# Four pieces of side work moved between the turns of a projection pipeline

## What was changed

- In qa's last turn the matmuls that copy the rotated keys to all partitions, and ScalarE's copies of them out of PSUM, move from p = 2 and 3 to p = 4 and 5.
- In hg's last turn ScalarE's exponential of the decay of head 0 moves from p = 12, where it stood in front of the copy of the turned probabilities (probs_t), to p = 13.
- The sigmoid of hg's last group leaves the end of hg for m1's first turn, p = 0, behind the split of that chunk's weights; the table load and the wait that followed it change accordingly, and ScalarE no longer waits for attn_x. VectorE's wait for that sigmoid moves from the start of m1 to the first reader, head_full.
- TensorE's wait for the last part of attn_x moves from in front of m1 to behind m1's first chunk.

```diff
-                    if p == 3:
+                    if p == 5:
                         act.wait_ge(S1["dup"], 2)
                         for b in range(4):
...
-                    if p == 12 and final:
+                    if p == 13 and final:
                         head_decay(0)
...
                 job(J["hg"], None, side, None, True)
-                gate_function(J["hg"].iters - 1, 3)
 
 
             if runs("m1"):
-                act.preload_act_table_set("natural_log_exp_and_others")
-                act.wait_ge(S1["lo"], 5)
-
                 def side(i, p, final):
+                    if is_first(i) and p == 0:
+                        gate_function(J["hg"].iters - 1, 3)
+                        act.preload_act_table_set("natural_log_exp_and_others")
                     head_side(i, p, is_first(i), False)
...
             def head_full(h):
 
+                dve.wait_ge(SH["act"], 12)
                 dve.wait_ge(SH["rs"], h + 1)
...
             if runs("m1"):
-                dve.wait_ge(SH["act"], 12)
                 dve.wait_ge(level_ld, 16)
...
-                    if p == 2:
+                    if p == 4:
 
                         pe.wait_ge(S1["kr"], 1)
                         for g in range(2):
...
             if runs("m1"):
-                pe.wait_ge(S1["lo"], 5)
-                job(J["m1"], lambda g: attn_x if g % 2 else X, None, head_side)
+                def side(i, p):
+                    if is_first(i) and p == 0:
+                        pe.wait_ge(S1["lo"], 5)
+                    head_side(i, p)
+                job(J["m1"], lambda g: attn_x if g % 2 else X, None, side)
```

## What the kernel has to compute

```python
h = rmsnorm(x, g_pre_mix[l]) * (1.0 + scale1) + shift1
proj = h @ w_in[l]
q_a, k_a, v_a, q_h, f_h, i_h, g_h, gate_a, gate_h = jnp.split(proj, splits, axis=-1)
...
y_a = sliding_window_attention(qa, ka, va, attn_sinks[l]) @ w_attn_proj[l]
o_h = hgrn2_recurrence(q_h, f_h, i_h, lb_table[l])
o_h = rmsnorm(o_h, hg_norm[l]).reshape(B, S, HG_V_WIDTH).astype(x.dtype)
y_h = (o_h * jax.nn.sigmoid(g_h)) @ w_hgrn_proj[l]
merged = jax.nn.sigmoid(gate_a) * y_a + jax.nn.sigmoid(gate_h) * y_h
...
# hgrn2_recurrence, per head
f = lb + (1.0 - lb) * jax.nn.sigmoid(f_raw); key = 1.0 - f; logf = jnp.log(f)
bc = jnp.cumsum(chunks(logf))                       # inside a chunk of 64
decay = jnp.where(causal, jnp.exp(bt[t] - bt[s]), 0.0)
```

## The kernel as it stood

| | before |
|---|---|
| median of 3 runs | 2715.49 us (2714.68 to 2716.55) |
| the profiled execution | 2715.57 us |
| its span | 2713.7 us |
| mean granted TensorE clock | 0.975 |
| TensorE matmuls busy | 2589.9 us (95%) |
| VectorE busy | 1822.2 us (67%) |
| ScalarE busy | 1317.3 us (49%) |
| DMA traffic | 550.70 MB, mean 203 GB/s |

### Profiler output for the unedited kernel

The page is one execution under the profiler, slowest core; times in us unless marked ns, Lnnn a source line. Parts: engine busy times, 40 slices in busy tenths (PEclk is TensorE's granted clock), DMA queues, the critical chain, the costliest instruction groups (busy, mean ns, idle before and its releaser), DMA issues.

```text
span 2713.7 us, 42005 instructions
## 1 busy us (share of the span) xinstructions
PE 2589.9 (95%) x15018; PEld 2247.2 (83%) x15018; DVE 1822.2 (67%) x2222; ACT 1317.3 (49%) x1701; POOL 31.0 (1%) x36
## 2 busy tenths in 40 slices
PE   4899989999997999999999989999999999999997
PEld 4778878888786888888888868888888888888886
DVE  6779997777777555676555555566577774477764
ACT  1435555566444444434444444555555554455542
POOL 0000000000000000000000000030000000000000
PEclk8699999999998999999999989999999999999999
DMA  9889984555684666798666545544555556555564
GB/s 375 314 281 317 314 270 139 162 156 155 203 271 123 185 185 185 231 305 262 186 186 186 182 143 162 177 151 148 171 162 185 185 186 202 187 172 185 188 203 134
DMA packets 491944, 550.70 MB, mean 203 GB/s; under 512 B 18776, under 2 KB 448864, under 8 KB 491840
## 3 DMA queue, kind: packets, MB, share of 16 engines
q1 hardware_dynamic: 489840, 542.10, 62.3%
q0 software_dynamic: 2000, 7.22, 0.9%
HBM read 547.14 MB, written 2.11 MB: 202 GB/s over the span
## 4 chain that ended last, share of the span: by engine, by line
PE 79%; DVE 9%; issue 5%; ACT 3%; DMA 2%; SPq 1%; DVEq 0%; ACTq 0%; POOL 0%
PE psg L1797 74%; PE pss L1797 5%; DVE w_lo L1168 2%; DVE gate_acc_mix L1149 2%; ACT w_hi L657 2%; DMA raw<-in_w_in 1%; SPq L521 1%; DMA stage<-in_w_ada 1%; DVE first_acc L1246 0%; DVE proj L1132 0%; DMA raw<-in_w_out 0%; DVE Pq L1376 0%; ACT X L738 0%; ACT sq L738 0%; DVE decay L1378 0%
## 5 line engine op out<-in xcount | busy, mean ns | idle before, releaser
L1797 PE MATMUL psg<-X,w_hi 128*128 128x512 f32 x4512 | 1607.9, 402 | 27.9 <-issue 14.7
L1168 DVE TENSOR_TENSOR w_lo<-raw,w_hi 128x1024 fp32r<-128x1024 f32 x832 | 1010.2, 1229 | 694.8 <-ACT w_hi L657 685.1
L657 ACT ACTIVATE w_hi<-raw 128x1024 fp32r<-128x1024 f32 x832 | 867.8, 1057 | 884.4 <-PE psg L1797 842.8
L1797 PE MATMUL psg<-X,w_lo 128*128 128x256 f32 x4512 | 1250.3, 282 | 0.0
L1797 PEld LDWEIGHTS psg<-X,w_hi 128*128 128x128 f32 x4512 | 848.2, 190 | 226.6 <-issue 19.1
L1797 PEld LDWEIGHTS psg<-X,w_lo 128*128 128x128 f32 x4512 | 860.2, 191 | 14.0 <-issue 1.4
L1797 PE MATMUL psg<-hid,w_hi 128*128 128x512 f32 x1664 | 584.7, 395 | 0.2 <-issue 0.2
L1797 PE MATMUL psg<-hid,w_lo 128*128 128x256 f32 x1664 | 458.1, 279 | 0.0
L1797 PEld LDWEIGHTS psg<-hid,w_hi 128*128 128x128 f32 x1664 | 309.5, 187 | 71.3 <-issue 0.6
L1797 PEld LDWEIGHTS psg<-hid,w_lo 128*128 128x128 f32 x1664 | 312.1, 188 | 3.9
L642 ACT ACTIVATE half<-psg 128x512 f32<-128x512 f32 x205 | 119.3, 582 | 10.3 <-PE psg L1797 10.1
(11 more groups left out here) (297 smaller groups left out, 1570.5 us busy)
## 6 DMA issues: line engine op xcount, KB each, us to landing
raw<-in_w_in SPq DMA_DIRECT2D x212, 512.0 KB, 4.5
raw<-in_w_ffn_in SPq DMA_DIRECT2D x176, 512.0 KB, 3.7
raw<-in_w_up SPq DMA_DIRECT2D x176, 512.0 KB, 5.0
raw<-in_w_ffn_out SPq DMA_DIRECT2D x88, 512.0 KB, 4.7
raw<-in_w_down SPq DMA_DIRECT2D x88, 512.0 KB, 3.5
gate_w_mix<-in_w_ada SPq DMA_DIRECT2D x160, 256.0 KB, 5.4
stage<-in_w_ada SPq DMA_DIRECT2D x64, 512.0 KB, 10.6
raw<-in_w_out SPq DMA_DIRECT2D x64, 512.0 KB, 3.5
```

Source lines behind the costliest of these rows:

```text
L657: nc.scalar.activation(w_hi[:, half_slot(j, p), :, :], raw[:, slot_of(j, p), :, :], ACT.Copy).then_inc(hi_ready, 1)
L1168: nc.vector.tensor_tensor(w_lo[:, hs, :, :], raw[:, slot_of(j, p), :, :], w_hi[:, hs, :, :].bitcast(F32), ALU.subtract).then_inc(raw_used, 1)
L1797: return nc.tensor.matmul(out_, l, r_, start=start, stop=stop)
```

## A guess before measuring

TensorE, nearly always busy in qa, hg and m1, was taken to pace the stages behind. 7.5 us from qa plus 1 us at the end of hg gave 8.5 us, so 2707 us, between 2702 and 2712.

## On the chip

Run time stayed within half a per cent, down by 0.33%.

| | before | after |
|---|---|---|
| median of 5 runs | 2715.49 us (2712.36 to 2716.66) | 2705.48 us (2703.74 to 2705.91) |
| span of the profiled execution | 2713.7 us | 2701.8 us |
| mean granted TensorE clock | 0.975 | 0.979 |
| TensorE matmuls busy | 2589.9 us | 2581.0 us |

The ratio of the times is 0.9967, with a 95% interval of 0.9956 to 0.9978: 9.0 us less, between 6.0 and 11.9 us. The kernel became faster by about a third of a per cent, for the forecast of 2707 us.

A forecast was written before the change was run, and what follows sets the result against it.

The forecast's parts named there:

- Wait and clock, 8.7 us: qa's last turn: moving the key copies saves the 4.4 us wait, 2.5 us for the next chunk and 1.8 us for the copies.
- the copies' term: Key copies in qa: 1.8 us saved, as the stretch of 3.57 us no longer runs at the low clock.
- What comes through, 7.5 us: Of qa's 8.7 us, 7.5 us kept, as VectorE and the transfers follow less closely; all of it reaches the end.
- The end of hg, 1 us: hg's last turn into m1: head 0's last product comes about 3.6 us sooner, low clock costs about 2.5 us; 1 us left.
- the clock's loss: Work behind TensorE's wait for head 0's products in m1 runs at a low clock, costing about 2.5 us.
- m1's first chunk and the long wait: Start of m1: the first chunk runs early, near 394 us, then TensorE stands some 11 us at head 0's products.
- Order on ScalarE: End of hg: the probs_t copy no longer stands behind the decay's exponential, so TensorE loses its 5.6 us wait.
- The last sigmoid: Moved to m1: with two table loads of 1.28 us each it falls into the wait for products and costs nothing.
- The way to the other side: Transfers, full until 163 us, swallow qa's gain and m1's longer stand keeps the clock low some 9 us: 2717 us.
- The other half of that way: Start of m1: the longer stand keeps the clock low for some 9 us instead of 5.

## Looking back

### Why the prediction was right, and which term was small

The prediction gave 2707 us, 8.5 us less than before; measured were 2705.48 us against 2715.49 us, a ratio of 0.9967 (0.9956 to 0.9978).

**The main cause is the place of the key copies.** TensorE stood 4.4 us for the rotated keys in qa, and the matmuls behind that wait ran at 1.2 GHz. With the copies two chunks later both vanish: from VectorE's last add for the rotated keys to its first product for the rotated queries it takes 27.4 us instead of 35.5 us, 8.0 us less. It is 27.3 to 27.7 us in all five traces with the copies moved, and 35.5 and 35.6 us in the two with them in their old place (a third, in which the wait was filled with work, is told below). With that part of the change alone the kernel took 2707.62 us beside 2714.17 us, 6.8 us less (3.8 to 9.5); with everything but that part, 2711.16 us, 3.3 us less (0.5 to 5.7).

- *Wait and clock, 8.7 us.* The prediction added the wait of 4.4 us, 2.5 us for a chunk of 5.34 us at the low clock and 1.8 us for the copies. With TensorE kept busy through the wait in the kernel before, by matmuls of constants, the clock stayed up, the chunk took 2.90 us, and the copies with the short matmuls beside them took 1.8 to 2.1 us instead of 3.57 us. So the copies' term was 1.5 to 1.8 us, and the sum 8.3 to 8.6 us. That filling ran 1.6 us past the keys, so only 2.3 us of the some 4 us that the clock gave back reached the rotated queries (33.2 us), and its one timed execution (2715.26 us) was no faster than the kernel before.
- *What comes through, 7.5 us.* The prediction held back about a microsecond because VectorE and the transfers would not follow. The trace shows it: VectorE's work in qa comes 7.6 us sooner, as it had been idle for 7.56 us before and is now busy through. Both are counted from the keys' last add. The first weights of hg then come 8.0 us sooner, as their transfer took 5.70 us and not 6.11 us. The gain passes unchanged through hg, with 159.4 us from the first to the last rotated query in both traces.
- *The end of hg, 1 us.* This is the term that was mis-sized; between the two profiled executions it measured 2.5 us. The path was right: the copy of the turned probabilities no longer waits for the exponential, TensorE's 5.6 us wait goes, VectorE's idle time of 3.58 us goes, and r_c, the last of head 0's products, comes 3.7 us sooner behind the last rotated query. But the prediction took the whole of the clock's loss from 3.6 us. It overlooked that before, when r_c was ready, TensorE was still 0.74 us short of finishing a chunk at that same low clock (5.28 us). So the product matmuls can start 4.3 us sooner. And the loss was 1.9 us, not 2.5: those matmuls took 4.52 us instead of 2.65 us. 4.3 less 1.9 is 2.5 us, with rounding. Other traces give the spread: m1's second chunk starts 61.4 us behind the last rotated query with the whole change and 61.3 us with all but the key copies; in three traces with the end of hg as before it starts 63.8, 64.0 and 65.1 us behind it. The differences among the three go with the time that the clock stayed low behind the old 5.6 us wait: the chunk behind it took 4.23, 4.32 and 5.02 us.
- *m1's first chunk and the long wait.* That TensorE would stand some 11 us at head 0's products was right (11.7 us). Running that chunk early buys nothing, as VectorE's products decide when m1 goes on. With the wait for attn_x put back in front of the chunk, m1's second chunk came 0.7 us sooner: the chunk then took the low clock on itself, mostly in the shadow of VectorE (it ended 0.95 us behind r_c), and the product matmuls ran in 3.0 us. With TensorE kept busy through the wait instead they took 2.65 us, and the second chunk came 1.5 us sooner than with the change. Both were executed once, in 2707.13 us and 2702.54 us, which is too few to tell such steps from the kernel's time; they rest on the traces.
- *Order on ScalarE.* With the exponential back in front of the copy, the second chunk of m1 started 63.8 us behind the last rotated query, as before the change, although the clock happened to come back sooner there and brought r_c 1.7 us sooner. So in this trace the exchange carries all that this place saves.
- *The last sigmoid* was said to fall into the new wait and cost nothing. It doesn't fall into it: ScalarE stood 8.86 us for VectorE's proj and began the first table load only at 399.29 us, when TensorE's wait was over. The sigmoid runs at 400.59 us between two table loads, while TensorE works on the products, and the next split of weights behind it waits for TensorE 3.62 us, so no cost shows. It was not tried alone. The Trainium skill, "ScalarE: Activation LUTs", section "What ACT_TABLE_LOAD costs", states about 1283 ns for the load itself; the traces agree, with 1.28 us for each.
- *The way to the other side*, transfers that swallow the gain in qa: they stayed full to 165 us (1.07 of the engines' time, as measured), and TensorE waited for none of them directly. What it waits for the rotated queries, 1.5 us against 1.2 us before, hangs through ScalarE and VectorE on the transfer of hg's first weights (5.70 us). The other half of that way, a clock that stays low for longer, did come: the granted clock was low from about 392.3 to 402.5 us, some 10 us. But TensorE had only the 4.5 us of product matmuls to do in it, so it cost 1.9 us.

Of the 11.9 us between the two profiled spans, 8.0 lie in qa, 2.5 at the end of hg and 1.1 ahead of the change, where nothing was changed; 0.3 us are spread behind. The 1.1 us ahead of the change are part of why the spans differ by more than the medians do (10.0 us).

### What to carry to other kernels

Price a wait of TensorE as the wait plus what the low clock behind it costs: here 4.4 us of waiting cost 8.3 to 8.6 us, of which 8.0 us reached the next job. When another engine's chain ends the wait, starting work early in front of it saved nothing here: it moved the idle time to just before the critical work, which then ran at the low clock. Work left there that can take the slow clock in the shadow of the other engine was worth 0.7 us, and an array kept busy 1.5 us, in one trace each; a filling that runs on too long gives part of it back. And look in an in-order engine's queue for a long operation that itself waits (the exponential for its input) in front of a short one that TensorE needs; exchange them where the long one's reader is later.

### What the runs showed of the hardware

- Behind the same wait of 5.6 us for probs_t, the same work ran low for different lengths in different executions: the chunk behind it took 4.23 us in the trace of before, 4.32 us with only the key copies moved, 5.02 us with TensorE kept busy in its wait for the keys and 2.95 us with the whole change but the exponential back in front of the copy; at full clock it takes 2.8 us. So a cost of this kind is known to a microsecond or two only. The Trainium skill, "TensorE: Matmul & The Clock Gate", section "What's actually happening", says that the activity monitor's window runs freely, so that the point of the rise varies with where the first matmul falls in it; these rows show that the point varies, not what it varies with.
- Matmuls of constants whose result nobody reads kept the granted clock at 1.00 through waits of 4 and of 12 us, in one trace each; they overran the end of the wait by 1.6 and 0.5 us.
